# Making the small half of thirteen expert tiles on VectorE instead of storing and loading it

## The chip, the cores and the metric

The kernel runs on one core of one Trainium2 chip. The metric is the device time of one execution in microseconds, as the median over runs. In the text, PE is TensorE, DVE is VectorE, ACT is ScalarE, POOL is GpSimd and SP is SyncE, which here only issues DMAs.

## The reference, cut to what matters

Two sequences of 512 tokens by 1024 features, `x_prompt` and `x_sample`, go through the same encoder layer with the same weights. The layer mixes tokens (a Fourier branch and a windowed attention branch, merged by gates), normalises, and then applies PEER, a mixture of 128 × 128 = 16384 tiny experts. For every token it picks 8 × 16 = 128 experts, and

```
ue = u[eidx].astype(f32)
act = gelu(einsum('cd,chkd->chk', xc, ue), approximate=False)
ve = v[eidx].astype(f32)
return einsum('chk,chkd->cd', gate * act, ve)
```

`u` and `v` are each 16384 rows of 1024 float32, that is 64 MiB.

## The kernel before, in words

**Two halves of a number.** PE multiplies in a reduced form of float32 (`F32R`). To keep the accuracy, each operand is split into a large part (`hi`, written by ACT as a copy that rounds) and a small part (`lo` = raw − hi), and each product is three matmuls: hi·hi, hi·lo, lo·hi (helper `three`, lines 1310 to 1312). A tile of u has 128 experts: 128 partitions × 1024 float32, 512 KB.

**The prompt (s == 0).** PE runs the dense activation of all 128 expert tiles. For each tile SP loads `u_raw` (4 buffers, `DEEP`), ACT makes `w_hi` (2 buffers), POOL makes `u_lo` (4 buffers, line 826), and SP stores `u_lo` to `lo_dram` (line 464), so that the second sequence need not make it again.

**The sample (s == 1), first pass.** The same tiles n = 0 to 127 once more. ACT makes `w_hi` (`split_u`, line 702), and SP loads `u_lo` back from `lo_dram` (line 498) for tile n + 4 as soon as PE is done with tile n. Each tile takes 24 matmuls; its result goes through gelu (ACT line 721, at the end of the tile) to `act_dram`. In the 64 tiles from `GATES_AT` = 55 on, n = 55 to 118, PE also builds the gate matrix: one batch of 8 tokens per tile, batch = n − 55, with 8 more small matmuls (line 1615) on `hot_row` and `hot_col`, which DVE makes in `spread_batch` (lines 1260, 1261, 1263). These have two buffers, so DVE may begin the batch b + 2 only when PE has ended batch b:

```
def spread_batch(batch):
    j, t0 = batch % 2, BATCH * batch
    dve.wait_ge(hot_used, batch + 1)
```

(`hot_used` starts at 2 and rises by 1 at the end of each batch on PE.)

**The rows of the prompt.** The prompt's second half of PEER is done sparsely beside all this: for each of 512 (token block, choice) pairs POOL gathers 128 rows of v (`v_row`, 4 buffers, line 877, 512 KB each) and, in turn with it, one activation per token (`value`, line 860), and DVE adds the scaled row to `acc` (line 967). How many rows DVE adds where is written out by hand: 2 ahead of every `spread_batch`, then `LAST_ROWS` = 18 in one go after the last batch. POOL gives all its gathers in one stream and is held back only by the four buffers.

**The sample, second pass.** For each of 128 tiles of v: DVE multiplies activation and gate (`ga`, line 1279), ACT rounds v and `ga` (lines 764, 766), DVE makes both small parts (lines 1282, 1284), PE does 24 matmuls, and DVE adds one or two rows. The gates come back from DRAM in groups of eight tiles, `g_in`; the first group is asked for in two parts by ACT at n = 121 and n = 125 (line 771).

**Order.** Each engine runs its own list in the order of the code; SP's DMAs too are issued in the order of the list, each behind the waits ahead of it. The semaphores are counters.

Of the kernel before, what the change touches and what calls it, by code (L numbers as in the profile page):

```python
# [5 lines left out]
F32 = mybir.dt.float32  # L6
# [69 lines left out]
ROWS_DEEP = 4  # L76
START_ROWS, UNIT_ROWS = 0, 3
GAP_ROWS, GAPS = 1, 10
BATCH_ROWS, LAST_ROWS = 2, 18
FIRST_VALUES = 18  # L80
PAIRS = 3
# [12 lines left out]

def reloaded(n):

    return True


ROWS_LAYER = rows_before(LAYER_TILES - 1)  # L100
# [25 lines left out]
def made_upto(n):  # L126

    return len([m for m in MADE if m <= n])


def rows_at_tile(n):

    gates = n - GATES_AT
    return ROWS_LAYER + GAPS * GAP_ROWS * NT * n // GATES_AT if gates < 0 else rows_at_batch(min(gates, GATE_BATCHES))
# [19 lines left out]
def encoder(nc, x, p_t, weights, u_t, v_rows, keys_t, sink, emb_g, emb_b, ln1_g, ln1_b, ln2_g, ln2_b,  # L154
            identity, key_iota, group_dft, token_dft, attn_bias, out):
    ln_params = [(emb_g, emb_b), (ln1_g, ln1_b), (ln2_g, ln2_b)]
    with ExitStack() as ctx:
# [6 lines left out]
        def sem(name):  # L164
            return ctx.enter_context(nc.semaphore(name))
# [119 lines left out]
        w_lo_made = [sem(f"w_lo_made{h}") for h in range(2)]  # L285
        w_used, mixed_ps = sem("w_used"), sem("mixed_ps")
        w_kept, pair_in = [sem(f"w_kept{k}") for k in range(2)], [sem(f"pair_in{k}") for k in range(PAIRS)]
        u_lo_stored, u_lo_back = ([sem(f"{n}{k}") for k in range(DEEP)] for n in ("u_lo_stored", "u_lo_back"))
        var_made, std_made, ln_done = sem("var_made"), sem("std_made"), sem("ln_done")
        xt_ps, xt_hi_made, xt_lo_made = sem("xt_ps"), sem("xt_hi_made"), sem("xt_lo_made")  # L290
# [69 lines left out]
        def _(sp):  # L360
# [55 lines left out]
            for s in range(SEQS):  # L416
# [67 lines left out]
                else:  # L484
# [5 lines left out]
                    for n in range(EXPERT_TILES):  # L490
                        sp.wait_ge(w_hi_made, STREAM + n + 1)
                        if not reloaded(n):
                            sp.wait_ge(w_lo_made[1], 2 + STREAM + made_upto(n))
                        if n + DEEP < EXPERT_TILES:
                            load_u(n + DEEP)
                        if n + DEEP in RELOADED:
                            sp.wait_ge(w_used, made(mu + n))
                            sp.dma_start(u_lo[n % DEEP][:].bitcast(F32), lo_dram[n + DEEP]).then_inc(u_lo_back[n % DEEP], 16)
                        if n + DEEP >= EXPERT_TILES:
                            load_v(n + DEEP - EXPERT_TILES)  # L500
                        done, left = divmod(n - GATES_AT, PIECE_BATCHES)
                        if left == 0 and 0 < done <= PIECES:
                            piece = done - 1
                            sp.wait_ge(g_copied, 4 + 2 * PIECE_BATCHES * done)
                            sp.dma_start(g_dram[piece], g_tile[:, piece % 2]).then_inc(g_stored[piece % 2], 16)
                        store_act(s, n)
                        if n >= EXPERT_TILES - DEEP:
                            load_act(n - EXPERT_TILES + DEEP)
# [309 lines left out]
        def _(pool):  # L818
# [71 lines left out]
            pool.wait_ge(resid_stored, 16 * NT)  # L890
            for tt in range(2):
                fetch_acc(tt)
            for n in MADE:
                m = STREAM + LAYER_TILES + n
                fetch_rows(rows_at_tile(n))
                pool.wait_ge(w_hi_made, STREAM + n + 1)
                split(u_lo[n % DEEP][:], w_hi[:, m % 2, :], u_raw[:, n % DEEP, :])
            fetch_rows(GATHERS)
            store_prompt(NT - 1)
            for tt in range(NT):  # L900
# [4 lines left out]
        def _(dve):  # L905
# [349 lines left out]
            def spread_batch(batch):  # L1255
# [6 lines left out]
                dve.drain()  # L1262
                dve.tensor_tensor(hot_row[:, j], hot_row[:, j], gates, ALU.mult).then_inc(hot_made, 1)

            for batch in range(2):
                spread_batch(batch)
            for batch in range(GATE_BATCHES):
                add_rows(BATCH_ROWS)
                if batch + 2 < GATE_BATCHES:
                    spread_batch(batch + 2)  # L1270
            add_rows(LAST_ROWS)

            v_raw = u_raw
            for n in range(EXPERT_TILES):
# [28 lines left out]
        def _(pe):  # L1303
# [290 lines left out]
            for n in range(EXPERT_TILES):  # L1594
                m, slot = mu + n, n % DEEP
                batch = n - GATES_AT
                if n in CHOICE_AT:
                    turn_chosen(CHOICE_AT.index(n))
                pe.wait_ge(act_made, EXPERT_TILES + n + 1)
                pe.wait_ge(w_hi_made, STREAM + n + 1)  # L1600
                if reloaded(n):
                    pe.wait_ge(u_lo_back[slot], 16 * (kept_before(n) + 1))
                else:
                    for half in range(2):
                        pe.wait_ge(w_lo_made[half], 2 + STREAM + made_upto(n))
                if 0 <= batch < GATE_BATCHES:
                    pe.wait_ge(hot_made, batch + 1)
                    pe.wait_ge(g_copied, 2 * batch + 2)
                for k in range(KD):
                    w = slice(k * P, (k + 1) * P)  # L1610
                    mm = three(ps[:, n % 2, :], w_hi[:, m % 2, w], u_lo[slot][:, w], xt_hi[:, k, :], xt_lo[:, k, :], k == 0, k == KD - 1)
                    if k == KD - 1:
                        mm.then_inc(w_used, 1)
                    if 0 <= batch < GATE_BATCHES:
                        mm = pe.matmul(ps[:, 4 + 2 * (batch % 2) + k // 4, cols_of(k % 4)], hot_col[:, batch % 2, k, :], hot_row[:, batch % 2, k, :],  # L1615
                                       start=True, stop=True)
                        if k == KD - 1:
                            mm.then_inc(hot_used, 1)
# [109 lines left out]
```

## Time and profile before

| what | value |
|---|---|
| runs | 3342.38, 3344.1, 3346.1 us, median 3344.1 |
| profiled execution | 3337.22 us, its span 3335.4 us |
| PE busy | 3211.9 us, 96% of the span |
| DVE busy | 1965.4 us, 59% |
| POOL busy | 1844.5 us, 55% |
| ACT busy | 1027.8 us, 31% |
| chain that ended last | PE 55%, POOL 19%, issue 16%, DMA 5%, DVE 3% |
| DMA | 988.38 MB, mean 296 GB/s |

The shares are means over the whole span. The DMA rate is about 240 GB/s while the prompt's tiles run and over 370 GB/s in the fortieths of the span that hold the gate batches, so the stages have to be looked at one by one. The profiled execution is one execution, 6.9 us below the median of the runs.

### The profile page before, as it was taken

The page shows a single profiled execution, that of the slowest core. Times are in us where ns is not written, and L with a number is a line of the kernel's source. Part 1 is how long each engine was busy: PE and PEld are TensorE (multiplying, and loading weights), DVE is VectorE, ACT ScalarE, POOL GpSimd, SP SyncE. Part 2 cuts the span into 40 slices and gives each one's busy share as a digit, 9 for nine tenths or more (in the row PEclk, how much of TensorE's full clock was granted, in tenths as well). Part 3 has the DMA queues.
Part 4 walks back from the last instruction along what each step waited for, and adds up shares of the span by engine and source line. Part 5 has one row for each costly group of instructions (what it writes and reads, how often), then busy time and mean ns, then how long its engine had stood idle before and what let it go on. Part 6 is the DMA issues. An engine that isn't in the chain of part 4 may idle for free.

```text
span 3335.4 us, 40494 instructions
## 1 busy us (share of the span) xinstructions
PE 3211.9 (96%) x14740; PEld 2635.0 (79%) x14740; DVE 1965.4 (59%) x3363; ACT 1027.8 (31%) x1427; POOL 1844.5 (55%) x1430
## 2 busy tenths in 40 slices
PE   7999899999999999999999999999999999999998
PEld 6677687888888888578788888888887777887786
DVE  3521314995100001854658997888885777887788
ACT  2432222333322222400103333444453222332222
POOL 3034334655544443675564332777676788888871
PEclk9999899999999999999999999999999999999999
DMA  6268678777777777598789998999999999999994
GB/s 241 97 208 281 219 239 300 247 243 240 244 241 241 243 241 276 155 370 321 277 323 361 315 330 288 376 398 393 392 393 411 380 343 327 332 356 346 342 344 179
DMA packets 322554, 988.38 MB, mean 296 GB/s; under 512 B 46912, under 2 KB 80192, under 8 KB 310976
## 3 DMA queue, kind: packets, MB, share of 16 engines
q1 hardware_dynamic: 226960, 708.80, 60.6%
q0 software_dynamic: 91264, 272.96, 22.5%
q10 hardware_dynamic: 4144, 4.19, 0.4%
q8 instruction: 110, 1.80, 0.2%
q14 instruction: 76, 0.62, 0.1%
HBM read 737.28 MB, written 248.51 MB: 296 GB/s over the span
## 4 chain that ended last, share of the span: by engine, by line
PE 55%; POOL 19%; issue 16%; DMA 5%; DVE 3%; DVEq 1%; ACT 0%; SPq 0%; POOLq 0%; ACTq 0%
PE ps L1310 17%; PE ps L1312 17%; PE ps L1311 17%; POOL value L860 7%; POOL v_row L877 7%; POOL w_lo L826 4%; PE ps L1615 3%; DMA v_row<-in_v_rows,row_i 2%; POOL u_lo L826 1%; DMA u_lo<-lo_dram 1%; DVE acc L967 1%; DMA act_in<-act_dram 1%; DMA pair<-pair_dram 1%; PE ps L1445 0%; PE ps L1533 0%
## 5 line engine op out<-in xcount | busy, mean ns | idle before, releaser
L1310 PE MATMUL ps<-xt_hi,w_hi 128*128 128x512 f32 (+1 forms) x2424 | 989.1, 408 | 17.9 <-DMA u_lo<-lo_dram 8.0
L877 POOL DMA_INDIRECT v_row<-in_v_rows,row_i x512 | 666.5, 1302 | 516.6 <-DVE acc L967 404.5
L1311 PE MATMUL ps<-xt_lo,w_hi 128*128 128x512 f32 (+1 forms) x2424 | 940.5, 388 | 0.0
L967 DVE SCALAR_TENSOR_TENSOR acc<-v_row,share,acc 128x1024 f32<-128x1024 f32 x512 | 658.1, 1285 | 271.4 <-DMA v_row<-in_v_rows,row_i 237.4
L1312 PE MATMUL ps<-xt_hi,u_lo 128*128 128x512 f32 x2048 | 801.5, 391 | 0.0
L860 POOL DMA_INDIRECT value<-act_dram,value_i x512 | 632.6, 1236 | 202.6 <-issue 153.6
L826 POOL TENSOR_TENSOR u_lo<-u_raw,w_hi 128x512 fp32r<-128x512 f32 x256 | 359.8, 1427 | 345.6 <-ACT w_hi L702 338.6
L1310 PEld LDWEIGHTS ps<-xt_hi,w_hi 128*128 128x128 f32 x2424 | 459.7, 190 | 98.2 <-issue 9.6
L1311 PEld LDWEIGHTS ps<-xt_lo,w_hi 128*128 128x128 f32 x2424 | 459.8, 190 | 71.2 <-issue 0.2
L1312 PEld LDWEIGHTS ps<-xt_hi,u_lo 128*128 128x128 f32 x2048 | 385.3, 188 | 82.1
L721 ACT ACTIVATE act_t<-ps 128x512 f32<-128x512 f32 x256 | 153.1, 598 | 953.7 <-PE ps L1312 953.7
L1310 PE MATMUL ps<-w_hi,a_hi 128*128 128x512 f32 x1008 | 396.4, 393 | 21.9 <-DVE a_lo L1284 21.8
L1312 PE MATMUL ps<-w_hi,a_lo 128*128 128x512 f32 x1008 | 394.9, 392 | 0.0
L1311 PE MATMUL ps<-u_lo,a_hi 128*128 128x512 f32 x1008 | 394.7, 392 | 0.0
L826 POOL TENSOR_TENSOR w_lo<-w_raw,w_hi 128x512 fp32r<-128x512 f32 x138 | 180.8, 1331 | 356.2 <-ACT w_hi L538 356.2
L702 ACT ACTIVATE w_hi<-u_raw 128x1024 fp32r<-128x1024 f32 x256 | 272.0, 1063 | 61.0 <-DMA u_raw<-in_u_t 25.7
L933 DVE TENSOR_TENSOR xt_lo<-ps,xt_hi 128x512 fp32r<-128x512 f32 x32 | 20.3, 681 | 405.9 <-ACT xt_hi L548 405.9
L764 ACT ACTIVATE w_hi<-u_raw 128x1024 fp32r<-128x1024 f32 x126 | 133.6, 1060 | 376.4 <-PE ps L1312 370.5
L1310 PEld LDWEIGHTS ps<-w_hi,a_hi 128*128 128x128 f32 x1008 | 190.8, 189 | 67.4 <-DVE u_lo L1282 20.8
L1615 PEld LDWEIGHTS ps<-hot_row,hot_col 128*128 128x128 f32 x1024 | 192.2, 188 | 44.5
L1312 PEld LDWEIGHTS ps<-w_hi,a_lo 128*128 128x128 f32 x1008 | 190.6, 189 | 40.0
L1311 PEld LDWEIGHTS ps<-u_lo,a_hi 128*128 128x128 f32 x1008 | 191.0, 189 | 39.3
(220 smaller groups left out, 4115.6 us busy)
## 6 DMA issues: line engine op xcount, KB each, us to landing
u_raw<-in_u_t SPq DMA_DIRECT2D x256, 512.0 KB, 5.8
pair<-pair_dram SPq DMA_DIRECT2D x69, 1024.0 KB, 7.0
lo_dram<-u_lo SPq DMA_DIRECT2D x128, 512.0 KB, 5.3
act_dram<-act_t SPq DMA_DIRECT2D x256, 256.0 KB, 4.2
u_lo<-lo_dram SPq DMA_DIRECT2D x128, 512.0 KB, 8.1
u_raw<-in_v_rows SPq DMA_DIRECT2D x128, 512.0 KB, 6.3
w_raw<-in_weights SPq DMA_DIRECT2D x69, 512.0 KB, 5.2
pair_dram<-w_hi SPq DMA_DIRECT2D x69, 512.0 KB, 5.7
```

Of the source, the lines that this page charges most:

```text
L702: act.activation(w_hi[:, (mu + n) % 2, :], u_raw[:, slot, :], ACT.Copy).then_inc(w_hi_made, 1)
L721: act.activation(act_t[:, slot, :], ps[:, n % 2, :], ACT.Gelu).then_inc(act_made, 1)
L764: act.activation(v_hi, u_raw[:, n % DEEP, :], ACT.Copy).then_inc(v_hi_made, 1)
L826: pool.tensor_tensor(lo[:, here], raw[:, here], hi[:, here].bitcast(F32), ALU.subtract).then_inc(w_lo_made[half], 1)
L860: pool.indirect_dma_start(out=value[:, tt, k:k + 1], out_offset=None, in_=values, in_offset=bass.IndirectOffsetOnAxis(ap=value_i[:, tt, k: ...
L877: pool.indirect_dma_start(out=v_row[:, i % ROWS_DEEP, :], out_offset=None, in_=v_rows, in_offset=bass.IndirectOffsetOnAxis(ap=row_i[:, tt, ...
L933: dve.tensor_tensor(xt_lo[there], ps[:, n % 4, :].rearrange("p (k t) -> p k t", k=4), xt_hi[there].bitcast(F32), ALU.subtract).then_inc(xt ...
L967: dve.scalar_tensor_tensor(out=there, in0=v_row[:, i % ROWS_DEEP, :], scalar=share[:, tt, k:k + 1], in1=there, op0=ALU.mult, op1=ALU.add). ...
L1310: pe.matmul(where, lh, rh, start=first, stop=False)
L1311: pe.matmul(where, lh, rl, start=False, stop=False)
L1312: return pe.matmul(where, ll, rh, start=False, stop=last)
L1615: mm = pe.matmul(ps[:, 4 + 2 * (batch % 2) + k // 4, cols_of(k % 4)], hot_col[:, batch % 2, k, :], hot_row[:, batch % 2, k, :], start=True ...
```

## The change

Tiles n = 115 to 127 of u (`MADE_FROM` = `GATES_AT` + 60) are no longer stored to `lo_dram` in the prompt and no longer loaded in the sample. DVE makes their `u_lo` in the sample's first pass from `u_raw` and `w_hi`, in one instruction of 128 × 1024 (`rest_of_u`), and PE waits for the new semaphore `u_lo_made`. For n = 115 to 119 it stands in the loop over batches, behind the `spread_batch` of that turn; the 18 rows that stood in one go are spread between the instructions for n = 120 to 127. SP waits for `u_lo_made` before it loads over `u_raw`. The branch on POOL that goes away was empty before (`MADE` was an empty list).

```diff
+MADE_FROM = GATES_AT + 60
 def reloaded(n):
-    return True
+    return n < MADE_FROM
...
                         if not reloaded(n):
-                            sp.wait_ge(w_lo_made[1], 2 + STREAM + made_upto(n))
+                            sp.wait_ge(u_lo_made, made_upto(n))
...
+            def rest_of_u(n):
+                dve.wait_ge(w_hi_made, STREAM + n + 1)
+                dve.tensor_tensor(u_lo[n % DEEP][:], u_raw[:, n % DEEP, :], w_hi[:, (STREAM + LAYER_TILES + n) % 2, :].bitcast(F32),
+                                  ALU.subtract).then_inc(u_lo_made, 1)
+
             for batch in range(2):
                 spread_batch(batch)
             for batch in range(GATE_BATCHES):
                 add_rows(BATCH_ROWS)
                 if batch + 2 < GATE_BATCHES:
                     spread_batch(batch + 2)
-            add_rows(LAST_ROWS)
+                if GATES_AT + 1 + batch in MADE:
+                    rest_of_u(GATES_AT + 1 + batch)
+            added = 0
+            for n in range(GATES_AT + 1 + GATE_BATCHES, EXPERT_TILES):
+                rest_of_u(n)
+                upto = LAST_ROWS * (n - GATES_AT - GATE_BATCHES) // (EXPERT_TILES - 1 - GATES_AT - GATE_BATCHES)
+                add_rows(upto - added)
+                added = upto
...
                 else:
-                    for half in range(2):
-                        pe.wait_ge(w_lo_made[half], 2 + STREAM + made_upto(n))
+                    pe.wait_ge(u_lo_made, made_upto(n))
```

On DVE, where the turns batch = 59 and 60 of the loop stand (the two rows, the spreading of batch 61 or 62), the list reads before:

```order
L967 SCALAR_TENSOR_TENSOR acc_74<-v_row_73,share_78,acc_74 128x1024 x2
L1260 TENSOR_TENSOR hot_row_134<-all_t_127,iota_50 128x1024
L1261 TENSOR_TENSOR hot_col_133<-all_t_127,iota_50 128x1024
L1263 TENSOR_TENSOR hot_row_134<-hot_row_134,all_t_127 128x1024
L967 SCALAR_TENSOR_TENSOR acc_74<-v_row_73,share_78,acc_74 128x1024 x2
```

and in the changed kernel (its lines are three lower in this part; `u_lo3` is the buffer of tile 115, `u_lo0` that of tile 116):

```order
L964 SCALAR_TENSOR_TENSOR acc_74<-v_row_73,share_78,acc_74 128x1024 x2
L1257 TENSOR_TENSOR hot_row_134<-all_t_127,iota_50 128x1024
L1258 TENSOR_TENSOR hot_col_133<-all_t_127,iota_50 128x1024
L1260 TENSOR_TENSOR hot_row_134<-hot_row_134,all_t_127 128x1024
L1264 TENSOR_TENSOR u_lo3_71<-u_raw_130,w_hi_65 128x1024
L964 SCALAR_TENSOR_TENSOR acc_74<-v_row_73,share_78,acc_74 128x1024 x2
L1257 TENSOR_TENSOR hot_row_134<-all_t_127,iota_50 128x1024
L1258 TENSOR_TENSOR hot_col_133<-all_t_127,iota_50 128x1024
L1260 TENSOR_TENSOR hot_row_134<-hot_row_134,all_t_127 128x1024
L1264 TENSOR_TENSOR u_lo0_68<-u_raw_130,w_hi_65 128x1024
```

The new instruction of tile 115 stands behind the three of batch 61, the first of which waits for the end of batch 59 (tile 114) on PE; that of tile 116 stands in the same way behind batch 62, and that of tile 117 behind batch 63.

Behind the last batch DVE had one block of 2 + 2 + 18 rows before the second pass (the one of 128 × 16 scales the next sixteen shares):

```order
L1263 TENSOR_TENSOR hot_row_134<-hot_row_134,all_t_127 128x1024
L967 SCALAR_TENSOR_TENSOR acc_74<-v_row_73,share_78,acc_74 128x1024 x2
L960 TENSOR_TENSOR share_78<-share_78,value_77 128x16
L967 SCALAR_TENSOR_TENSOR acc_74<-v_row_73,share_78,acc_74 128x1024 x16
L960 TENSOR_TENSOR share_78<-share_78,value_77 128x16
L967 SCALAR_TENSOR_TENSOR acc_74<-v_row_73,share_78,acc_74 128x1024 x4
L1279 TENSOR_TENSOR ga_139<-act_in_136,g_in0_137 128x512
```

Now, from tile 118 to tile 122:

```order
L1264 TENSOR_TENSOR u_lo2_70<-u_raw_130,w_hi_65 128x1024
L957 TENSOR_TENSOR share_78<-share_78,value_77 128x16
L964 SCALAR_TENSOR_TENSOR acc_74<-v_row_73,share_78,acc_74 128x1024 x2
L1264 TENSOR_TENSOR u_lo3_71<-u_raw_130,w_hi_65 128x1024
L1264 TENSOR_TENSOR u_lo0_68<-u_raw_130,w_hi_65 128x1024
L964 SCALAR_TENSOR_TENSOR acc_74<-v_row_73,share_78,acc_74 128x1024 x2
L1264 TENSOR_TENSOR u_lo1_69<-u_raw_130,w_hi_65 128x1024
L964 SCALAR_TENSOR_TENSOR acc_74<-v_row_73,share_78,acc_74 128x1024 x2
L1264 TENSOR_TENSOR u_lo2_70<-u_raw_130,w_hi_65 128x1024
```

Two or three rows stand between the instructions of two tiles, and each instruction waits for `w_hi` of its tile.

SP's list loses the thirteen loads. Where tiles 118 to 120 stood, before:

```order
L396 DMA act_dram<-act_t_128 128x512
L392 DMA u_raw_130<-in_u_t 128x1024
L498 DMA u_lo3_71<-lo_dram 128x1024
L505 DMA g_dram<-g_tile_135 128x4096
L396 DMA act_dram<-act_t_128 128x512
L392 DMA u_raw_130<-in_u_t 128x1024
L498 DMA u_lo0_68<-lo_dram 128x1024
```

and in the changed kernel:

```order
L398 DMA act_dram<-act_t_128 128x512
L394 DMA u_raw_130<-in_u_t 128x1024
L507 DMA g_dram<-g_tile_135 128x4096
L398 DMA act_dram<-act_t_128 128x512
L394 DMA u_raw_130<-in_u_t 128x1024
L398 DMA act_dram<-act_t_128 128x512
```

The order of what is left is the same.

## Rows read from the trace of the kernel before

**Rows 1.** Windows of tiles 115-118, of tiles 119-127, of the second pass.
```profile
core 0: us, PE busy (x) PEld busy (x) DVE busy (x) ACT busy (x) POOL busy (x), PEclk, DMA share, GB/s
2507.40:2536.76 29.36, 29.36 (x164) 25.21 (x162) 22.28 (x19) 13.69 (x16) 21.80 (x18) 1.00 1.03 412
2536.76:2595.00 58.24, 51.87 (x219) 41.26 (x217) 23.18 (x19) 16.25 (x20) 40.62 (x38) 0.97 1.04 409
...
2600.20:3323.70 723.50, 706.72 (x3072) 580.03 (x3072) 587.66 (x636) 211.42 (x260) 535.55 (x384) 0.99 0.92 329
```

**Rows 2.** Waits of PE, 2536 to 2601 us: total, times, longest.
```profile
PE ps L1310 <- DMA u_lo<-lo_dram: 6.4, 4, 3.2
PE ps L1310 <- DVE a_lo L1284: 5.1, 1, 5.1
```

**Rows 3.** Timeline of DVE, start and duration: a batch's spreading.
```profile
2522.37 1.22 DVE L1260 TENSOR_TENSOR hot_row<-all_t,iota 128x1024 f32<-128x1024 f32 x1 [0.92 <-PE ps L1615]
...
2524.80 1.23 DVE L1263 TENSOR_TENSOR hot_row<-hot_row,all_t 128x1024 f32<-128x1024 f32 x1
```

**Rows 4.** Timeline of PE: the first matmul of tiles 117 and 119.
```profile
2522.09 0.47 PE L1310 MATMUL ps<-xt_hi,w_hi 128*128 128x512 f32 x1
...
2536.76 0.47 PE L1310 MATMUL ps<-xt_hi,w_hi 128*128 128x512 f32 x1
```

**Rows 5.** Timeline of PE: end of the first pass, start of the second.
```profile
2594.67 0.39 PE L1312 MATMUL ps<-xt_hi,u_lo 128*128 128x512 f32 x1
2600.20 0.76 PE L1310 MATMUL ps<-w_hi,a_hi 128*128 128x512 f32 x1 [5.14 <-DVE a_lo L1284]
2600.76 0.63 PE L1311 MATMUL ps<-u_lo,a_hi 128*128 128x512 f32 x1
```

**Rows 6.** Windows of 4 us: PE busy (matmuls), granted clock, DMA.
```profile
2598.00:2602.00 4.00, 1.80 (x4) 0.77 1.04 406
2602.00:2606.00 4.00, 4.00 (x16) 0.80 1.05 404
```

**Rows 7.** Timeline of DVE behind the last batch (22 rows in all).
```profile
2527.06 1.28 DVE L967 SCALAR_TENSOR_TENSOR acc<-v_row,share,acc 128x1024 f32<-128x1024 f32 x1 [1.03 <-DMA v_row<-in_v_rows,row_i]
...
2547.38 1.29 DVE L967 SCALAR_TENSOR_TENSOR acc<-v_row,share,acc 128x1024 f32<-128x1024 f32 x1 [1.00 <-DMA v_row<-in_v_rows,row_i]
...
2593.75 1.28 DVE L967 SCALAR_TENSOR_TENSOR acc<-v_row,share,acc 128x1024 f32<-128x1024 f32 x1 [1.62 <-DMA v_row<-in_v_rows,row_i]
2597.62 0.69 DVE L1279 TENSOR_TENSOR ga<-act_in,g_in 128x512 f32<-128x512 f32 x1 [2.59 <-DMA act_in<-act_dram]
...
2599.37 0.68 DVE L1284 TENSOR_TENSOR a_lo<-ga,a_hi 128x512 fp32r<-128x512 f32 x1
```

**Rows 8.** Timeline of ACT: gelu of tiles 119 and 120, rounding.
```profile
2542.52 0.60 ACT L721 ACTIVATE act_t<-ps 128x512 f32<-128x512 f32 x1 [2.26 <-PE ps L1312]
2543.02 1.05 ACT L702 ACTIVATE w_hi<-u_raw 128x1024 fp32r<-128x1024 f32 x1
2547.96 0.60 ACT L721 ACTIVATE act_t<-ps 128x512 f32<-128x512 f32 x1 [3.89 <-PE ps L1312]
...
2572.22 1.06 ACT L702 ACTIVATE w_hi<-u_raw 128x1024 fp32r<-128x1024 f32 x1 [6.12 <-DMA u_raw<-in_u_t]
```

**Rows 9.** DMAs issued from 2540 to 2600 us: KB each, us to landing.
```profile
u_lo<-lo_dram SPq DMA_DIRECT2D x5, 512.0 KB, 21.5
...
g_in<-g_dram ACTq DMA_DIRECT2D x1, 256.0 KB, 11.6
```

**Rows 10.** Timeline of POOL: gathers beside and behind DVE's spreading.
```profile
2522.57 1.85 POOL L860 DMA_INDIRECT value<-act_dram,value_i  x1 [0.31 <-issue]
2524.72 0.94 POOL L877 DMA_INDIRECT v_row<-in_v_rows,row_i  x1 [0.30 <-issue]
```

**Rows 11.** Timeline of PE: start of the sample, after the prompt.
```profile
1256.17 0.55 PE L1310 MATMUL ps<-xt_hi,pair 128*128 128x256 f32 x1 [2.62 <-DMA pair<-pair_dram]
```

**Rows 12.** Timeline of PE: the first stall inside the second pass.
```profile
2696.37 0.47 PE L1310 MATMUL ps<-w_hi,a_hi 128*128 128x512 f32 x1 [1.82 <-DVE a_lo L1284]
```

More of the change, by code:

```diff
@@ L287, in encoder @@
         w_kept, pair_in = [sem(f"w_kept{k}") for k in range(2)], [sem(f"pair_in{k}") for k in range(PAIRS)]
+        u_lo_made = sem("u_lo_made")
         u_lo_stored, u_lo_back = ([sem(f"{n}{k}") for k in range(DEEP)] for n in ("u_lo_stored", "u_lo_back"))
@@ L892, in _ @@
                 fetch_acc(tt)
[L893 to L897, printed above, removed]
             fetch_rows(GATHERS)
```

## The prediction

> **What bounds the kernel now.** I first read the windows around the changed tiles, to see whether PE or the DMA sets the pace there, then PE's waits, then the timelines of the four engines.
>
> In tiles 115 to 118, the last four with gate batches, PE is busy for all of its 29.36 us [rows 1]: it never waits. A tile takes 7.33 us, half of the distance between the first matmuls of tiles 117 and 119 [rows 4]. In tiles 119 to 127 that changes. Without gates a tile needs 5.44 us, the distance between two gelus [rows 8], so nine would take 49.0 us. From 2536.76, where tile 119 begins, to 2600.20, where the second pass begins, 63.4 us go by [rows 4, 5]. **14.5 us** are lost there. The DMA runs at 409 GB/s, no more than in the stretch before it (412), and a load of `u_lo` takes 21.5 us to land [rows 1, 9]; the load for tile n + 4 is issued at the end of tile n, so it has three tiles, 16.3 us, before PE stands still. PE waits 6.4 us for it in four places and 5.1 us for `a_lo` at the start of the second pass [rows 2, 5]. `u_raw` is late too: ACT stood 6.12 us for it before one rounding [rows 8]. The rest of the 14.5 us is a lower clock and gaps that hang on those. So the tail of the first pass is bound by the DMA, what precedes it by PE. The second pass takes 723.5 us for 128 tiles, 27 more than 128 × 5.44 = 696 [rows 1]; its first stall comes at 2696.37, for DVE's `a_lo` [rows 12].
>
> **The change, part by part.** *Stores in the prompt.* Thirteen stores of 512 KB go. PE does not wait at the prompt's tiles; it waits 2.62 us for the first weight pair of the sample [rows 11], which SP issues behind the last store of activations, so that wait stays. I take nothing for it. Since the stores ran beside PE, they can't be worth more than that wait: 0 to 2.6 us.
>
> *Loads in the sample.* Thirteen loads of 512 KB (6.8 MB) go; at 409 GB/s that is 16.7 us of DMA work, all of it between the ends of tiles 111 and 123. It is worth at most what is lost there, 14.5 us, and at least nothing.
>
> *DVE's instruction, tiles 118 to 127.* Nearest rows: DVE's `u_lo` of the second pass has the same shape and operands; the spreading's instructions take 1.22 and 1.23 us [rows 3]. I take 1.22. It begins when `w_hi` is ready. In the gate-free tail ACT ends the rounding at 2544.07, 1.9 us after tile 120 begins (2536.76 + 5.44 = 2542.20) [rows 4, 8], so `u_lo` for tile 121 is ready 3.1 us into a tile of 5.44 and PE does not see it, if DVE is free. For tile 118 only two rows stand ahead of it, and for 119 and 120 there is nearly a tile of room. If that cover were gone, each would cost 1.2 us and up to the rows ahead of it.
>
> *The same, tiles 115 to 117.* Here the place decides. The instruction for tile 115 stands behind the spreading of batch 61, and that waits until PE has ended batch 59, which is tile 114. But tile 115 is the very next thing on PE. So PE, which today goes on without a gap, must wait for: 0.28 us until DVE starts (first matmul of tile 117 at 2522.09, spreading at 2522.37), the three instructions, from 2522.37 to 2526.03, that is 3.66 us [rows 3, 4], some 0.1 us to begin the next, 1.22 us for it, and 0.15 us to PE (`a_lo` ends at 2600.05, PE starts at 2600.20 [rows 5, 7]). That makes 5.4 us, and it recurs for tile 116 (behind batch 62, which waits for tile 115) and tile 117 (behind batch 63). Tile 118 has no spreading ahead of it. Nothing hides these stalls: what DVE could do beforehand, it does after. Behind the waiting PE stand gelu, its store and the next rounding, all of them 5.4 us late, which harms no one else. SP waits for `u_lo_made` before it loads `u_raw` of tile n + 4; that load is needed more than two tiles on, and what waits behind it on SP (gate store, activation store) comes later anyway. Three stalls: **16.2 us**.
>
> Each also lowers the clock. After the 5.14 us of idling before 2600.20 the granted clock is 0.77 and 0.80, between the levels of 1.2 and 2.4 GHz, for two windows; by 2606.00 PE has started 20 matmuls in 5.8 us where at 5.44 / 24 = 0.227 each they need 4.5: 1.3 us, and the matmuls of the slow stretch, such as the one at 2600.76, last 0.63 instead of 0.39 us [rows 5, 6]. I take 1.4 for each stall, 4.2 in all (bounds 0 and 6). So the stalls cost **20.4 us**.
>
> *What the removed loads give back.* Three terms remain of the 14.5 us. First, the gates: `ga` of tile 0 needs the last part of the first gate group, issued by ACT at the gelu of tile 125, 11.6 us to landing [rows 9]. From there to PE's first matmul it is 2.6 us (2597.62 to 2600.20) [rows 5, 7]. Issued 0.25 us into a stretch of two tiles (10.9 us), it makes PE wait 0.25 + 11.6 + 2.6 − 10.9 = 3.6 us. Second, the rows. DVE now needs 18 rows in eight tiles, 2.25 in 5.44 us, or one in 2.42. Today the first nine behind the last batch come every 2.54 us (2527.06 to 2547.38) and all 22 every 3.17 us (to 2593.75) [rows 7]. A row that is late now holds up the next `u_lo` and with it PE. Fifteen rows stand ahead of the one for tile 127, of which four wait in the buffers; the other eleven take 28 us at 2.54 and 35 at 3.17. The row block begins about 5 us into tile 119, four rows take 5 us, and the last `u_lo` must start about 42 us into the tail: 4 us to spare in the one case, 3 us late in the other. With less on the DMA I take 2.5 us of lateness (bounds 0 and 9). Third, the loads of `u_raw`: SP's queue is relieved of 0.5 MB in 1.25 per tile, I take 0. So of 14.5 us, 14.5 − 3.6 − 2.5 = **8.4 us** come back.
>
> *Sum.* 20.4 − 8.4 = +12.0 us. Against the profiled execution that is 3337.2 + 12.0 = 3349.2; the runs' median lies 6.9 above it, so I predict 3344.1 + 12.0 = 3356.1 us.
>
> A rule that bears on DVE's new instructions: POOL's gather takes 1.85 us while DVE spreads and 0.94 when it doesn't [rows 10]. The Trainium skill, SBUF — State Buffer, section "SBUF: two separate sides", says that a DVE instruction with two SBUF inputs and a GpSimd instruction that reads SBUF exclude one another for their whole duration. The trace agrees with an exclusion of about 0.9 us.
>
> **The rivals.**
> 1. *The tail stays bound by the DMA* (chance 0.17). For it: the rate at 409 GB/s in the window, rows and gate groups take the larger part of it. Against: 6.8 MB less in queues that are only some 15 us behind, and 20 us more for them to drain. Then nothing comes back: +20.4, 3364.5.
> 2. *The gathers slow down* (0.13). Each of eight `u_lo` in the tail holds a gather up for 1.85 − 0.94 = 0.9 us [rows 10], 7 us over 14 gathers, 0.5 us per row: 2.54 becomes 3.05, the eleven rows take 33.5 us and the last is some 2 us late beyond my term; with the start of the second pass that follows it, +16, 3360. The rule named above is this case.
> 3. *Everything comes back* (0.2). Neither gates nor rows are late, since the DMA has time to catch up during the stalls: 20.4 − 14.5 = +5.9, 3350. If the clock falls less, it is a few us lower.
> 4. *Faster* (0.06). The second pass loses 27 us to late rows and `a_lo`. If that were a backlog brought along from the tail, an emptied queue would save part of it: with three quarters of it, 20, the change ends at +5.9 − 20 = −14, 3330; the point from which it decides is 13 us saved. Against it: the first stall there comes 96 us after the start [rows 12], when nothing of the tail is left in a queue of 20 us.
> 5. *No stall at tiles 115 to 117.* It would need the spreading not to wait for PE. It waits today by 0.92 us [rows 3], so I give it 0.02: then −8, 3336.
>
> **How the numbers follow.** My own case has 0.42. 3356 is its time; its own range is 3352 to 3361, from the bounds of the clock and the rows. Up to rival 1 is 3365 and down to rival 3 is 3350, with 2 to 3 us for the median: 3347 to 3366. About 0.2%, 6.7 us, can be told from no change here. Slower by more than that: my case, rivals 1 and 2, and a third of rival 3, 0.78. Within: most of rival 3 and the small remains of the others, 0.16. Faster: rivals 4 and 5, less what falls within, 0.06.
>
> **What would show it.** Right: three gaps of PE of about 5.4 us ahead of tiles 115, 116 and 117, each ended by DVE's line 1264, and each followed by a lower clock; no gap ahead of 118 to 121; no wait for a load of `u_lo`; the first pass ends about 12 us later measured from the end of tile 114. The first step wrong: gaps there under 2 us. The give-back wrong: PE waits in tiles 122 to 127 by more than 4 us in all, ended by DVE behind a late row, or a start of the second pass later than 6 us after tile 127. What would make all of it wrong: a second pass that is shorter or longer than 723.5 us by over 5 us.

## The result

| | median of runs | lowest to highest | profiled execution, span |
|---|---|---|---|
| before | 3343.77 us (6 runs) | 3339.16 to 3346.1 | 3337.22, 3335.4 |
| changed | 3361.47 us (6 runs) | 3356.37 to 3366.6 | 3363.88, 3362.0 |

The ratio of changed to before is 1.0055, 95% interval 1.0042 to 1.0068: **slower by 18 us**, 0.55%, where 12 us had been forecast.

To see where the time went I cut each execution into stages. The end of a tile of the first pass is taken as the start of its gelu on ACT less 0.35 us, which gives for tiles 119 to the second pass of before 63.7 us (the prediction read 63.4 from PE's rows). The second pass runs from its first matmul to its last.

| profiled execution | up to the end of tile 114 | tiles 115 to 118 | tile 119 to the second pass | second pass | rest |
|---|---|---|---|---|---|
| before | 2507.1 | 29.3 | 63.7 | 723.4 | 11.8 |
| changed | 2518.1 | 51.2 | 60.2 | 720.7 | 11.8 |

The first column differs by 11 us in code that the change leaves alone on PE's side. It differs as much between executions of kernels that have the same instructions on PE up to there (2507.1 for before, 2521.1 for the third experiment, e3; the first, e1, stores as little as the changed kernel and was there at 2510.1), and the 35 runs of before beside the first four experiments spread from 3331 to 3352 us, but for one at 5460. I take it as the scatter of single executions. The two stages that the change touches give +21.9 − 3.5 = +18.4 us, the second pass −2.7.

The timeline of PE of the changed kernel, at the first matmuls of tiles 115, 116, 117 and 124 and of the second pass (start, duration; what stood idle before it), the last of which answers to [rows 5]:

```profile
2523.70 0.77 PE L1319 MATMUL ps<-xt_hi,w_hi 128*128 128x512 f32 x1 [5.11 <-issue]
...
2537.60 0.77 PE L1319 MATMUL ps<-xt_hi,w_hi 128*128 128x512 f32 x1 [5.05 <-issue]
...
2552.98 0.76 PE L1319 MATMUL ps<-xt_hi,w_hi 128*128 128x512 f32 x1 [5.04 <-issue]
...
2599.95 0.47 PE L1319 MATMUL ps<-xt_hi,w_hi 128*128 128x512 f32 x1 [2.86 <-DVE u_lo L1264]
...
2629.53 0.76 PE L1319 MATMUL ps<-w_hi,a_hi 128*128 128x512 f32 x1 [6.25 <-DVE a_lo L1293]
```

Three gaps of the same length stand where there were none. The profile puts them down to "issue"; what ended them shows DVE's timeline ahead of the first:

```profile
2518.63 1.23 DVE L1257 TENSOR_TENSOR hot_row<-all_t,iota 128x1024 f32<-128x1024 f32 x1 [0.92 <-PE ps L1623]
2519.77 1.22 DVE L1258 TENSOR_TENSOR hot_col<-all_t,iota 128x1024 f32<-128x1024 f32 x1
2521.06 1.23 DVE L1260 TENSOR_TENSOR hot_row<-hot_row,all_t 128x1024 f32<-128x1024 f32 x1
2522.21 1.28 DVE L1264 TENSOR_TENSOR u_lo<-u_raw,w_hi 128x1024 fp32r<-128x1024 f32 x1
```

DVE waits for PE's last small matmul, spreads, makes `u_lo` until 2523.49, and PE starts at 2523.70. The windows of the two stages and the second pass (as in [rows 1]):

```profile
2518.40:2569.30 50.90, 35.70 (x160) 29.95 (x159) 26.95 (x23) 13.25 (x16) 22.14 (x20) 0.83 0.63 207
2569.30:2629.50 60.20, 50.36 (x220) 40.40 (x219) 34.95 (x31) 17.74 (x23) 41.81 (x37) 0.97 0.99 368
2629.50:3350.40 720.90, 705.27 (x3072) 578.49 (x3072) 587.75 (x635) 210.75 (x260) 535.84 (x385) 0.99 0.93 328
```

In the first the granted clock falls to 0.83 and the DMA to 207 GB/s: everything waits there. In the second the DMA moves 368 GB/s instead of 409, though its engines' share still reads 0.99, and still 60.2 us go by where nine tiles take 49.0. DVE's timeline shows what holds the tail, at tile 124 and at the start of the second pass:

```profile
2594.01 1.29 DVE L964 SCALAR_TENSOR_TENSOR acc<-v_row,share,acc 128x1024 f32<-128x1024 f32 x1 [1.89 <-DMA v_row<-in_v_rows,row_i]
2597.38 1.28 DVE L964 SCALAR_TENSOR_TENSOR acc<-v_row,share,acc 128x1024 f32<-128x1024 f32 x1 [2.08 <-DMA v_row<-in_v_rows,row_i]
2598.58 1.22 DVE L1264 TENSOR_TENSOR u_lo<-u_raw,w_hi 128x1024 fp32r<-128x1024 f32 x1
...
2618.22 1.28 DVE L964 SCALAR_TENSOR_TENSOR acc<-v_row,share,acc 128x1024 f32<-128x1024 f32 x1 [0.82 <-DMA v_row<-in_v_rows,row_i]
2621.85 1.28 DVE L964 SCALAR_TENSOR_TENSOR acc<-v_row,share,acc 128x1024 f32<-128x1024 f32 x1 [2.34 <-DMA v_row<-in_v_rows,row_i]
2625.76 1.28 DVE L964 SCALAR_TENSOR_TENSOR acc<-v_row,share,acc 128x1024 f32<-128x1024 f32 x1 [2.62 <-DMA v_row<-in_v_rows,row_i]
2626.96 0.68 DVE L1288 TENSOR_TENSOR ga<-act_in,g_in 128x512 f32<-128x512 f32 x1
```

Late rows stand ahead of `u_lo` of tile 124, and the last three rows ahead of `ga`, which then starts at once. SP's and ACT's DMAs are not what is late: of those issued from 2560 to 2620 us, `u_raw` lands in 6.7 us (22.9 before) and the last part of the first gate group in 6.6 ([rows 9]: 11.6).

```profile
u_raw<-in_u_t SPq DMA_DIRECT2D x6, 512.0 KB, 6.7
...
g_in<-g_dram ACTq DMA_DIRECT2D x1, 256.0 KB, 6.6
```

What POOL did shows in its first gather of the tail's rows:

```profile
2576.59 1.30 POOL L879 DMA_INDIRECT v_row<-in_v_rows,row_i  x1 [11.29 <-DVE acc L964]
```

For 11.29 us it had stood still with all four buffers full: between 2559.5 and 2574.4 DVE took no row, since it waited for `w_hi` of tiles 119 and 120 (6.25 and 6.14 us). (The text on the change speaks of two or three rows between the instructions of two tiles; as its list shows, none stands between those for tiles 119 and 120.) From 2576.59 to 2626.6 it then gave one gather after the other, 0.30 us apart, 1.16 us each in the mean of the tail: 2.9 us for a row with its value. So in this tail POOL has no room. The rows came no faster than in the kernel before, where the last twelve ahead of the second pass took 3.0 us each as well, from here to the row at 2593.75 in [rows 7]:

```profile
2560.74 1.28 DVE L967 SCALAR_TENSOR_TENSOR acc<-v_row,share,acc 128x1024 f32<-128x1024 f32 x1 [7.59 <-DMA v_row<-in_v_rows,row_i]
```

### The profile page after: what moved, and what is told of

Same layout as the page of the kernel before. It is cut to its first block, busy times and chain, and to the rows that moved or that the text cites. A ratio compares the mean times of both kernels' runs of the same rounds, so it can differ in the third digit from the quotient of the medians.

```text
span 3362.0 us, 40485 instructions
## 1 busy us (share of the span) xinstructions
PE 3221.4 (96%) x14740; PEld 2640.4 (79%) x14740; DVE 1982.1 (59%) x3376; ACT 1026.8 (31%) x1427; POOL 1858.8 (55%) x1430
## 4 chain that ended last, share of the span: by engine, by line
PE 59%; POOL 18%; issue 15%; DMA 3%; DVE 3%; ACT 1%; DVEq 1%; SPq 0%; POOLq 0%; ACTq 0%
PE ps L1319 18%; PE ps L1321 18%; PE ps L1320 18%; POOL value L862 7%; POOL v_row L879 7%; POOL w_lo L828 4%; PE ps L1623 3%; DMA v_row<-in_v_rows,row_i 1%; DMA pair<-pair_dram 1%; DVE acc L964 1%; PE ps L1454 1%; PE ps L1542 0%; DMA pair_dram<-w_lo 0%; DMA u_lo<-lo_dram 0%; DMA lo_dram<-u_lo 0%
## 5 line engine op out<-in xcount | busy, mean ns | idle before, releaser
L879 POOL DMA_INDIRECT v_row<-in_v_rows,row_i x512 | 674.9, 1318 | 520.1 <-DVE acc L964 405.8
```

The lines of the kernel that those rows point to most:

```text
L879: pool.indirect_dma_start(out=v_row[:, i % ROWS_DEEP, :], out_offset=None, in_=v_rows, in_offset=bass.IndirectOffsetOnAxis(ap=row_i[:, tt, ...
```

## The experiments

Two theories stand from here on about the tail and the second pass. Theory A: the load on the DMA makes them late. Theory B: the stream of gathers that POOL issues for the rows does. About the stalls the theory is their place behind the spreading; the rival is that DVE has no room in a tile with a gate batch. Each kernel was timed in five rounds against the kernel before; the changed kernel is compared with them through its own ratio to before. The stages come from one profiled execution each, so a difference of a few us in one stage needs care. From tile 119 on e1 and e7 have the same instructions, and that stretch took 60.4 and 63.4 us in them; I take 3 us as its scatter.

| kernel | median, us | ratio to before (95%) | 115-118 | 119 to second pass | second pass |
|---|---|---|---|---|---|
| changed | 3361.5 | 1.0055 (1.0042 to 1.0068) | 51.2 | 60.2 | 720.7 |
| e1 | 3335.9 | 0.9984 (0.9969 to 0.9998) | 29.3 | 60.4 | 722.0 |
| e2 | 3335.2 | 0.9982 (0.9966 to 0.9998) | 29.3 | 62.2 | 722.3 |
| e3 | 3352.5 | 1.0040 (1.0024 to 1.0056) | 29.3 | 56.6 | 737.2 |
| e4 | 3337.1 | 0.9987 (0.9972 to 1.0002) | 29.3 | 58.7 | 722.3 |
| e5 | 3466.3 | 1.0380 (1.0367 to 1.0394) | 29.3 | 57.4 | 699.3 |
| e6 | 3335.7 | 0.9983 (0.9970 to 0.9996) | 29.3 | 57.6 | 724.3 |
| e7 | 3345.0 | 1.0006 (0.9996 to 1.0016) | 37.3 | 63.4 | 723.1 |
| e8 | 3476.7 | 1.0402 (1.0389 to 1.0416) | 29.3 | 66.1 | 697.9 |
| e9 | 3308.2 | 0.9899 (0.9883 to 0.9914) | 29.5 | 57.9 | 697.7 |
| e10 | 3321.1 | 0.9941 (0.9928 to 0.9955) | 29.3 | 67.9 | 699.7 |

**e1: `u_lo` at the head of the turn.**

```diff
             for batch in range(GATE_BATCHES):
+                if GATES_AT + 1 + batch in MADE:
+                    rest_of_u(GATES_AT + 1 + batch)
                 add_rows(BATCH_ROWS)
                 if batch + 2 < GATE_BATCHES:
                     spread_batch(batch + 2)
-                if GATES_AT + 1 + batch in MADE:
-                    rest_of_u(GATES_AT + 1 + batch)
```

> The changed kernel with one thing moved: in the loop over batches DVE makes u_lo of the next tile at the head of the turn, ahead of the two rows and of the spreading that waits for PE. Nothing else differs. Theory (the place makes the stalls): the three gaps of about 5.1 us ahead of tiles 115 to 117 vanish, and with them the slow clock behind them; these tiles took 21.9 us more than 7.33 each in the changed kernel. Part of it may come back as lost DMA time in the tail, so at least 12 us faster than the changed kernel: 3336 to 3346, against before between -8 and +2 us. Rival (DVE has no room for 1.2 us more in a tile with a gate batch, wherever it stands): the gaps shrink but stay over 1.5 us each, and the time is above 3352.

Tiles 115 to 118 take 29.3 us again, and the ratio falls from 1.0055 to 0.9984, 0.71% or 24 us. Here is DVE around the same place in e1:

```profile
2506.88 1.27 DVE L1264 TENSOR_TENSOR u_lo<-u_raw,w_hi 128x1024 fp32r<-128x1024 f32 x1
2508.25 2.66 DVE L964 SCALAR_TENSOR_TENSOR acc<-v_row,share,acc 128x1024 f32<-128x1024 f32 x2
2510.82 1.22 DVE L1257 TENSOR_TENSOR hot_row<-all_t,iota 128x1024 f32<-128x1024 f32 x1
2511.96 1.22 DVE L1258 TENSOR_TENSOR hot_col<-all_t,iota 128x1024 f32<-128x1024 f32 x1
2513.25 1.23 DVE L1260 TENSOR_TENSOR hot_row<-hot_row,all_t 128x1024 f32<-128x1024 f32 x1
2514.40 1.22 DVE L1264 TENSOR_TENSOR u_lo<-u_raw,w_hi 128x1024 fp32r<-128x1024 f32 x1
```

A turn is now 7.5 us (2506.88 to 2514.40) against PE's 7.33 and DVE never idles in it. It falls behind by 0.15 us a turn over three turns (up to `u_lo` of tile 118 at 2529.32), less in all than the 0.92 us that the spreading waited for PE until then. Over many more tiles it would run out of that. So the place made the stalls and the rival is out. The tail did not get longer (60.4 against 60.2): that the DMA could catch up during the stalls was worth nothing that can be seen there.

**e7: one stall.** As e1, but tile 115 keeps the place it has in the changed kernel.

```diff
+                if GATES_AT + 1 + batch in MADE[1:]:
+                    rest_of_u(GATES_AT + 1 + batch)
                 add_rows(BATCH_ROWS)
                 if batch + 2 < GATE_BATCHES:
                     spread_batch(batch + 2)
-                if GATES_AT + 1 + batch in MADE:
-                    rest_of_u(GATES_AT + 1 + batch)
+                if GATES_AT + 1 + batch == MADE[0]:
+                    rest_of_u(MADE[0])
```

> The changed kernel, but only the instruction of tile 115 stands behind the spreading; those of 116 to 119 stand at the head of their turns. The price of one stall by itself: one gap of 5.1 us ahead of tile 115, 6.6 to 8 us for tiles 115 to 118 over 29.3 us, and the whole 5 to 9 us above the kernel with none of them (3335.9), that is 3341 to 3345. If the three stalls share a common cost that comes once, it is nearer to the changed kernel's.

```profile
2514.20 0.77 PE L1321 MATMUL ps<-xt_hi,w_hi 128*128 128x512 f32 x1 [5.10 <-issue]
2514.76 0.63 PE L1322 MATMUL ps<-xt_lo,w_hi 128*128 128x512 f32 x1
```

One gap of 5.10 us; tiles 115 to 118 take 8.0 us more. Three of them took 21.9, 7.3 each. By the ratios the whole is 0.22% over e1, 7 us, with an uncertainty of nearly 6. So the price comes with each stall, and it is 5.3 us of waiting with 1.3 to 2.8 us of lower clock behind it: matmuls of 0.63 us instead of 0.39, with a granted clock of 0.50, that is 1.2 instead of 2.4 GHz, in the 3.8 us from 2514.2 on.

**e2: only tiles 120 to 127**, `MADE_FROM = GATES_AT + 65` in the changed kernel.

> The changed kernel with MADE_FROM = GATES_AT + 65, so that only tiles 120 to 127 are made on DVE, none in the tiles with gate batches; the 18 rows stay spread. It isolates the tail. Theory A (the tail was late through the DMA load): from the end of tile 118 to the second pass 63.4 us of before become 55 to 59, and the whole is 4 to 9 us faster than before. Theory B (the tail is paced by the gathered rows, one in about 3 us, all 18 of which stand ahead of the second pass on DVE): that stretch stays at 60 us or more, as in the changed kernel (60.2), PE waits ahead of the second pass for DVE behind a row, and the whole is within 4 us of before.

By its stage it speaks for B: 62.2 us in the tail, with late rows ahead of `u_lo` and of the second pass. By its median it is 0.18% faster than before, 6 us, more than B allowed. Its interval reaches from 0.7 to 11 us, so the sum decides nothing; it is as good as e1.

**e3: before, with 10 rows behind the last batch**, `BATCH_ROWS, LAST_ROWS = 2, 10`.

> The kernel before with 10 rows instead of 18 behind the last batch; the other eight are taken in the second pass, so no work is left out. u_lo is stored and loaded as before. Theory A (the DMA load makes the tail late): 8 rows are 4.2 MB or 10 us of the DMA, so the tail of 63.4 us shortens to about 55; the second pass gets one row more in 15 tiles. In all 0 to 8 us faster. Theory B (rows ahead of the second pass set its start): in before the rows ended 2.6 us before ga could start for another reason, so the tail gains little from having fewer of them in DVE's list, but their data still leave the DMA. If the tail stays at 62 us or more, neither the rows nor their load matter there.

Both theories missed. The tail gained 7.1 us as A said, though `u_lo` was still loaded late; but the second pass, which took over eight rows, got 13.8 us longer, and the whole 0.4% slower. A row costs 1.7 us there. This turned the question to the second pass, which I had taken as bound by PE with some stalls: each row more makes it longer.

**e4: rows earlier in the tail**, on e1.

```diff
             for n in range(GATES_AT + 1 + GATE_BATCHES, EXPERT_TILES):
-                rest_of_u(n)
-                upto = LAST_ROWS * (n - GATES_AT - GATE_BATCHES) // (EXPERT_TILES - 1 - GATES_AT - GATE_BATCHES)
+                upto = LAST_ROWS * (n - GATES_AT - GATE_BATCHES) // (EXPERT_TILES - GATES_AT - GATE_BATCHES)
                 add_rows(upto - added)
                 added = upto
+                rest_of_u(n)
+            add_rows(LAST_ROWS - added)
```

> As the first of these kernels (u_lo at the head of the turn), and in the tail two rows stand ahead of each u_lo from tile 120 on and two behind the last, instead of two or three behind each. DVE then takes its first rows one tile earlier, in the time in which it now waits for w_hi of tile 120, and has two instead of three rows between the last u_lo and the second pass. Theory B (the rows' stream stands idle while DVE waits, and paces the tail): 2 to 5 us faster than the first of these kernels. Theory A (DMA load): the same bytes, no difference over 2 us.

The tail is 1.7 us shorter, no more than its scatter, and the median is that of e1 within its interval, so B's 2 to 5 us did not come. What changed is where the loss stands. e1 loses 4.92 us of PE ahead of tile 124 and 3.44 ahead of the second pass. e4 loses 4.71 ahead of tile 121, behind a row for which DVE waited 6.80 us, and 1.35 ahead of the second pass, where `ga` now waited 2.52 us for `g_in`. The order of the rows moves the wait and does not take it away.

**e5: values early**, on e1: POOL's second kind of gather moves out of the tail and the second pass.

```diff
-                    fetch_value()
+                    for _ in range(2 if i < ROWS_LAYER else 5 if i < ROWS_CHOICE else 1):
+                        fetch_value()
```

(and a semaphore for each group of 16 values).

> On the kernel with u_lo at the head of the turn. POOL asks for the values (one gather each, ahead of or behind each row's gather) earlier: two per row in the layer stage, five per row in the choice stage, so that all 512 are in by about the 210th row and the tail and the second pass have gathers of rows only. Same gathers, same bytes; each group of 16 values has a semaphore of its own. Theory B (POOL's stream of gathers, 2.5 to 3 us for a row with its value, paces the tail and the second pass): the tail of 60.4 us goes to 55 or less, the second pass of 722 us to 700 to 712, the whole to 3310 to 3325. Theory A (DMA load): the bytes are the same, tail and second pass stay within 3 us, the whole within 4 us of the kernel it is made from (3335.9).

The whole is 130 us slower, and no theory had said so: from the prompt's last tile to the sample's first gelu it took 607 us instead of 522, from there to tile 114 803 instead of 735. Each row now had two to five gathers of values beside it instead of one, and DVE waited for rows: 231.6 us from 1257 to 1860 us, the layer stage, against 82.6 from 1257 to 1770 before. But the second pass took 699.3 us, 3 more than 128 tiles at 5.44. The tail took 57.4, which is neither B's 55 nor clear of A's 3 us. **e8** is the same edit on the kernel before:

> The kernel before (all u_lo stored and loaded) with the values asked for early as in the first of these kernels. Theory B: the second pass goes to 700 to 712 us as there, and the whole is 10 to 25 us faster than before; the tail stays longer than there, since the loads of u_lo are late by themselves (63.7 us or a few less). Theory A: no change over 4 us.

It too is slow for that reason, and its second pass takes 697.9 us. Its tail, with the loads of `u_lo`, takes 66.1 us.

**e6: fewer bytes, same gathers**, on e1. Left out is half of each of the sample's u tiles from 115 on, and of all v tiles (stale values are used in their place).

```diff
-            def load_u(n):
+            def load_u(n, late_u=True):
+                wide = T if late_u and n >= MADE_FROM else D
-                sp.dma_start(u_raw[:, n % DEEP, :], u_t[n]).then_inc(u_in[n % DEEP], 16)
+                sp.dma_start(u_raw[:, n % DEEP, 0:wide], u_t[n][:, 0:wide]).then_inc(u_in[n % DEEP], 16)
...
-                sp.dma_start(v_raw[:, n % DEEP, :], v_rows[n * P:(n + 1) * P, :]).then_inc(v_in[n % DEEP], 16)
+                sp.dma_start(v_raw[:, n % DEEP, 0:T], v_rows[n * P:(n + 1) * P, 0:T]).then_inc(v_in[n % DEEP], 16)
...
-                            load_u(n + DEEP)
+                            load_u(n + DEEP, False)
```

> On the kernel with u_lo at the head of the turn. Left out: the second half of each row of the sample's u tiles from 115 on and of all v tiles is not loaded (stale values are used), so 13 times 256 KB less up to the tail's end and 128 times 256 KB less in all of the second pass; POOL's gathers, the rows and all arithmetic are the same in number and size. Theory A (DMA load): tail from 60.4 to 54 to 56 us, the second pass shorter by 10 us or more. Theory B (POOL's gathers): tail over 58 us, second pass within 5 us of 722.

The windows of the second pass of e1, e6 and e9 (below), each in its own fence; the last two numbers are the DMA's share and GB/s, the fifth engine is POOL:

```profile
2599.76:3321.80 722.04, 706.54 (x3072) 579.48 (x3072) 588.38 (x635) 209.30 (x260) 535.01 (x385) 0.99 0.92 328
```

```profile
2602.20:3326.50 724.30, 707.47 (x3072) 580.69 (x3072) 589.08 (x635) 207.92 (x260) 536.48 (x386) 0.99 0.85 281
```

```profile
2597.47:3295.10 697.63, 696.98 (x3072) 576.39 (x3072) 590.89 (x635) 206.01 (x260) 493.49 (x332) 1.00 0.94 340
```

With 281 instead of 328 GB/s, and a DMA share of 0.85 instead of 0.92, the second pass takes as long as before; with 53 gathers less on POOL, more bytes per second and a higher share it is 24 us shorter. That settles the second pass: theory B.

The tail is not settled. Halving the loads gave 2.8 us and moving the values away (e5) 3.0, each no more than the scatter; taking eight rows out (e3) gave 7.1, and that takes away gathers and bytes alike. A third limit shows in e5. With the values gone POOL waits for a free buffer ahead of 16 of the tail's 19 rows, while DVE waits for rows to land, and from 2717.40 to 2735.46 one comes every 2.6 us. A row takes 8.8 us to land there, and there are four buffers. So beside POOL and the load on the DMA the number of buffers can set the pace; no run had more of them.

**e9: the values by a plan**, on e1: as before in the layer stage, two per row in the choice stage, 1.25 in the gate batches, none in the tail, the rest by row 488.

```diff
+def values_by(rows):
+    at = [(0, 18), (ROWS_LAYER, ROWS_LAYER + 18), (ROWS_CHOICE, 220), (ROWS_GATES - LAST_ROWS, 380), (ROWS_GATES, 380), (488, GATHERS), (GATHERS, GATHERS)]
+    for (r0, v0), (r1, v1) in zip(at, at[1:]):
+        if rows <= r1:
+            return v0 + (v1 - v0) * (rows - r0) // (r1 - r0)
...
-                    fetch_value()
                     rows_asked += 1
+                    while values_asked < min(GATHERS, values_by(rows_asked)):
+                        fetch_value()
```

> On the kernel with u_lo at the head of the turn. The values are asked for by a plan: as before in the layer stage (18 ahead), two per row in the choice stage (220 by row 162), one and a quarter per row in the gate batches (380 by row 290), none in the tail, then up to all 512 by row 488. So POOL has 18 gathers less in the tail and 72 less in the second pass than it had, and the layer stage, where the too early gathers of the experiment before cost some 85 us, is as it was. Theory B (POOL's stream paces the second pass): second pass 698 to 708 us instead of 722, tail 57 to 60, the whole 3312 to 3325. If the choice or the gate stage cannot bear more gathers, it shows as a later end of tile 114 (before it was 735 to 736 us behind the sample's first gelu).

3308.2 us, **33 us or 1.0% faster than before** and 53 faster than the changed kernel, 4 us below the range expected. PE is busy for 697.0 of 697.6 us of the second pass. What POOL did in it, in e1 and in e9 (busy, mean ns; idle before, and for whom):

```profile
L879 POOL DMA_INDIRECT v_row<-in_v_rows,row_i x200 | 280.8, 1404 | 85.6 <-issue 55.8 <-DVE acc L964 29.8
L862 POOL DMA_INDIRECT value<-act_dram,value_i x183 | 253.8, 1387 | 55.8 <-issue 55.8
```

```profile
L887 POOL DMA_INDIRECT v_row<-in_v_rows,row_i x200 | 302.8, 1514 | 120.9 <-DVE acc L973 73.1 <-issue 47.9
L870 POOL DMA_INDIRECT value<-act_dram,value_i x130 | 189.6, 1458 | 39.6 <-issue 39.6
```

In e1 POOL is busy 535 us, and 111.6 more go between gathers, together 90% of the 722 us; only for 30 does it wait for a free buffer. So it was nearly full, though its busy share reads 74%. In e9 it waits for DVE for 73 us.

**e10: before, with the same plan.**

> The kernel before with the same plan for the values. Second pass 698 to 708 us as there; the tail is late through the loads of u_lo, 62 to 66 us. So 3316 to 3332, and the difference to the kernel above, 3 to 7 us, is what making u_lo on DVE is worth in a place where it stalls nothing.

3321.1 us. The difference to e9 is 0.42% by the ratios, 14 us, and 12.8 between the medians, twice what I had expected; the runs of the two, 3302.3 to 3309.2 and 3316.7 to 3324.6, do not meet. With the plan, the loads of `u_lo` make the tail 10 us longer (67.9 against 57.9, and above the 62 to 66 expected). Why the tail of e10 is also 4 us longer than that of before, with fewer gathers in it, is open. So the idea of the change is worth some 13 us once two other things are mended, where in e1 it was worth 5 (0.7 to 10 by its interval).

## Why the prediction was right

The direction and the mechanism of the stalls held; the size was 12 against 18 us (17.7 between the medians), within the range of 3347 to 3366. In the profiled executions the terms add up: 12.0 forecast, 0.3 less for the waiting, 1.8 more for the clock, 4.9 less given back and a second pass 2.7 shorter make the 15.7 that the three stages show.

- **"Three stalls: 16.2 us."** Shown by e1 and e7. Idle 5.11, 5.05 and 5.04 us, with some 0.2 each that the rows don't count as idle, against 5.4 forecast. Right.
- **The clock, "I take 1.4 for each stall".** The three tiles took 6.6, 8.1 and 7.2 us over 7.33; less 5.3 that is 1.3, 2.8 and 1.9, 6.0 in all instead of 4.2. Too small by 1.8, at the bound given.
- **"Nothing hides these stalls" and no gap ahead of tiles 118 to 121.** Right: 118 took 7.34 us, the next 5.70 (one boundary from gate to plain tile, as before), 5.44, 5.44.
- **No wait for a load of `u_lo`, nothing for the stores.** Right as far as the trace shows: such waits are gone from the tail. The wait for the weight pair at the start of the sample was 3.67 us ([rows 11]: 2.62), so nothing came back there.
- **"What the removed loads give back … 8.4 us."** The step that failed in its size: 3.5 came back. Of the 11.2 us still lost in the tail, 3.1 stand at tile 124 and 6.2 ahead of the second pass, both behind late rows. The granted clock stayed at 1.00 up to the end of tile 127, so the other 1.9 are no lower clock but a wait of 0.8 ahead of tile 127, the boundary at tile 119 (0.3) and small gaps.
  - The term of the gates (3.6) came to nothing: that load landed in 6.6 us instead of 11.6, for which the prediction's own sum gives no wait.
  - The term of the rows ("With less on the DMA I take 2.5 us of lateness") was 9.3. The four rows in the buffers ended at 2580.97 and the other eleven at 2616.28. That is 35.3 us, the slower of the two figures weighed (28 and 35), for which the sum gives 3 us of lateness; 3.1 were measured. The other 6.2 the sum leaves out. It ends at `u_lo` of tile 127, and behind that three more rows stand ahead of `ga`. I had assumed that rows would come at 2.54 us once the DMA was relieved; that held only for the first nine of before, whose last twelve came every 3.0 us.
- **The signs.** The prediction called its give-back wrong for a start of the second pass later than 6 us after tile 127: it was 6.25. From the end of tile 114 the second pass began 18.4 us later than before, not 12.
- **Rivals.** The time came out nearest to rival 2 (+16, 3360), whose 3.05 us per row is also what was measured. Its reason is not: the mean gather in the tail went from 1.12 us before to 1.16, 0.1 us per row and not 0.5. By its own sum the last row would have been 1.5 us late (43.5 against 42) and not 2 beyond the term of 2.5, so the +16 was partly luck. Rival 1, nothing comes back, missed by 3.5 us of 14.5. Rival 3 fell: little came back, although the DMA could catch up in the stalls. Rival 4 asked whether the 27 us lost in the second pass came from a backlog; they did not, they came from POOL's stream, and e9 got 24 of them back.

## What to carry to other kernels

An instruction added to an engine that has room costs what it stands behind. 1.2 us on DVE cost 7.3 us on PE because it stood behind a wait for PE itself; at the head of the same turn it was free over the few turns tried. So look in a list written by hand for the last wait ahead of a new instruction, not at the engine's share.

An engine whose share reads 74% can be full: add the gaps between its instructions, and see how long it waits for others. And before work is moved from one stage to another, see whether the receiving stage has room on that engine: the same kind of gather, in too great a number, cost some 150 us up to tile 114 in e5, 24 in the second pass, and nothing that shows where the plan put them.

## What the runs showed of the hardware

A gather issued by POOL keeps it for 0.94 us at least and for 1.4 to 1.5 us in the mean beside the busy DVE of the second pass, and 0.30 us go by to the next one. It is 0.94 for 512 KB (`v_row`) and 0.95 for one number per token (`value`). So a row with its value takes 2.5 us of POOL alone, and some 3.4 at the means of the second pass. While the DMA moved 281, 328 or 340 GB/s, the second pass followed the number of gathers and not the bytes.

What lengthens a gather shows when each is held against DVE's timeline, from 2385 to 2795 us of the kernel before. 174 gathers began while a DVE instruction with two SBUF inputs was running. They took 1.43 us in the mean, and 1.90 where 0.9 to 1.2 us of that instruction were left. The other 60 began with none running, though in 33 cases one began before they ended, and none of them took more than 0.95. DVE itself was not held up: 53 additions of a row that began inside a gather took 1.28 us each, as the others did. So of the mutual exclusion that the prediction names the trace shows one side only: the gather waits for a running DVE instruction, and a DVE instruction goes on beside a running gather.

Two kernels with the same instructions on PE up to tile 114 reached it at times up to 14 us apart, with the same 7.33 us per gate tile. In the pair of before and changed, 7.1 of 11 us had arisen by the last tile of the prompt. What makes the difference was not looked into.
